# Splitting each weight unit on GpSimd in four column quarters

**Trace summary.** The page is one execution under the profiler, slowest core; times in us unless marked ns, Lnnn a source line. Parts: engine busy times, 40 slices in busy tenths (PEclk is TensorE's granted clock), DMA queues, the critical chain, the costliest instruction groups (busy, mean ns, idle before and its releaser), DMA issues.

```text
span 1478.7 us, 15808 instructions
## 1 busy us (share of the span) xinstructions
PE 1335.3 (90%) x6260; PEld 1064.5 (72%) x6260; DVE 770.3 (52%) x922; ACT 359.6 (24%) x627; POOL 805.6 (54%) x483
## 2 busy tenths in 40 slices
PE   3999996899999999999996558897959999999994
PEld 2777775778888888888774447655848888888883
DVE  7553444737744432135959883656276754441104
ACT  3123332212211211013252332335232221210001
POOL 6453333649766656686746031422376866655762
PEclk9999998999999999999998889897979999999997
DMA  5221110323333333333322012000203333322331
GB/s 209 83 88 43 43 59 28 114 71 100 100 90 96 97 93 98 98 115 102 103 78 71 2 50 64 15 29 15 86 29 114 100 92 95 99 82 90 98 87 57
DMA packets 35546, 117.67 MB, mean 80 GB/s; under 512 B 3952, under 2 KB 4464, under 8 KB 35344
## 3 DMA queue, kind: packets, MB, share of 16 engines
q1 hardware_dynamic: 34848, 115.18, 24.8%
q10 hardware_dynamic: 624, 1.47, 0.3%
HBM read 114.54 MB, written 2.10 MB: 79 GB/s over the span
## 4 chain that ended last, share of the span: by engine, by line
PE 76%; DVE 14%; POOL 4%; issue 3%; ACT 2%; DMA 1%; SPq 0%; DVEq 0%; POOLq 0%; ACTq 0%
PE PS L386 23%; PE PS L388 22%; PE PS L387 22%; POOL WL L347 2%; DVE LVS L1559 2%; PE PS L489 2%; DVE SAB L1589 1%; DVE ACC L1263 1%; POOL WH L344 1%; PE PS L509 1%; PE PS L785 1%; DVE TMP L1543 1%; DVE LVB L1559 1%; PE PS L500 1%; PE PS L770 1%
## 5 line engine op out<-in xcount | busy, mean ns | idle before, releaser
L344 POOL TENSOR_SCALAR WH<-RAW 128x1024 fp32r<-128x1024 f32 (+1 forms) x227 | 248.9, 1097 | 558.1 <-DMA RAW<-in_w 557.7
L347 POOL TENSOR_TENSOR WL<-RAW,WH 128x1024 fp32r<-128x1024 f32 (+1 forms) x227 | 523.9, 2308 | 18.9
L386 PE MATMUL PS<-AH,WH 128*128 128x512 f32 x928 | 374.2, 403 | 40.7 <-DVE AL L1253 22.8
L387 PE MATMUL PS<-AL,WH 128*128 128x512 f32 x928 | 365.7, 394 | 0.0
L388 PE MATMUL PS<-AH,WL 128*128 128x512 f32 x928 | 365.6, 394 | 0.0
L386 PEld LDWEIGHTS PS<-AH,WH 128*128 128x128 f32 x928 | 176.6, 190 | 96.7 <-issue 46.2
L388 PEld LDWEIGHTS PS<-AH,WL 128*128 128x128 f32 x928 | 176.8, 191 | 38.1
L387 PEld LDWEIGHTS PS<-AL,WH 128*128 128x128 f32 x928 | 177.1, 191 | 37.1 <-issue 1.9
L386 PE MATMUL PS<-SH,WH 128*128 128x512 f32 x352 | 136.9, 389 | 0.0
L387 PE MATMUL PS<-SL,WH 128*128 128x512 f32 x352 | 136.9, 389 | 0.0
L388 PE MATMUL PS<-SH,WL 128*128 128x512 f32 x352 | 136.9, 389 | 0.0
(11 more groups left out here) (267 smaller groups left out, 1832.2 us busy)
## 6 DMA issues: line engine op xcount, KB each, us to landing
RAW<-in_w SPq DMA_DIRECT2D x163, 512.0 KB, 3.5
RAW<-in_w SPq DMA_DIRECT2D x32, 384.0 KB, 3.0
RAW<-in_w SPq DMA_DIRECT2D x32, 320.0 KB, 2.9
X<-in_x SPq DMA_DIRECT2D x4, 512.0 KB, 8.3
BT<-in_bias SPq DMA_DIRECT2D x1, 2048.0 KB, 14.7
out<-X SPq DMA_DIRECT2D x8, 256.0 KB, 2.2
PIN<-in_p ACTq DMA_DIRECT2D x1, 512.0 KB, 3.4
SEL<-in_selectors ACTq DMA_DIRECT2D x1, 512.0 KB, 3.6
```

The costliest lines, as they stand in the source:

```text
L344: nc.gpsimd.tensor_scalar(WH[:, slot, 0:width], RAW[:, slot, 0:width], 1.0, 1.0, ALU.mult, ALU.mult).then_inc(s_hi, 1)
L347: nc.gpsimd.tensor_tensor(WL[:, slot, 0:width], RAW[:, slot, 0:width], WH[:, slot, 0:width].bitcast(F32), ALU.subtract).then_inc(s_split, 1)
L386: nc.tensor.matmul(o, lh, rh, start=start, stop=False)
L387: nc.tensor.matmul(o, lh, rl, start=False, stop=False)
```

**Old kernel.**

| | value |
|---|---|
| time, median of 3 runs | 1478.75 us (1478.51 to 1479.13) |
| profiled execution, its own time | 1480.55 us |
| span of the profiled execution | 1478.7 us |
| PE busy | 1335.3 us (90%) |
| DVE busy | 770.3 us (52%) |
| ACT busy | 359.6 us (24%) |
| POOL (GpSimd) busy | 805.6 us (54%), of which the copy (L344) 248.9 and the subtraction (L347) 523.9 |
| chain that ended last | PE 76%, DVE 14%, POOL 4% |
| GpSimd on that chain | six units between 271.60 and 296.85 us, eight between 1057.99 and 1087.66 us |

**Reference program.**

```python
def first_block(x, ...):
    h = rmsnorm(x, g_mix)
    z = h @ w_in                      # conv part, q, k, v
    ...                               # gated conv, dilated attention
    x = x + y @ w_out
    h = rmsnorm(x, g_ffn)
    gate = causal_dwconv3(h @ w_gate, ffn_conv_w, ffn_conv_b)
    x = x + (silu(gate) * (h @ w_up)) @ w_down      # D_FF = 2816
    ple_gate = sigmoid(rmsnorm(x, g_ple) @ w_ple_gate)
    return x + ple_gate * (p @ w_ple_proj)

def second_block(x, ...):
    mix = hybrid_mixer(rms_norm(x, pre), ...)       # mLSTM and gated linear attention, both directions
    x = x + rms_norm(mix, post)
    ff = (gelu(dwconv3(h @ w_gate, ...)) * (h @ w_up)) @ w_down
    return x + rms_norm(ff, fpost)
```

**Modification.** The copy and the subtraction of a unit are each made in four instructions of a quarter of the columns (256, 192 or 160 instead of 1024, 768 or 640), in turn: copy of a quarter, subtraction of that quarter, copy of the next. Each subtraction waits for its copy, so that `s_hi` counts four per unit. `s_split` is counted once, by the last subtraction, as before; nothing changes for PE or the DMA queue.

```diff
-                nc.gpsimd.tensor_scalar(WH[:, slot, 0:width], RAW[:, slot, 0:width], 1.0, 1.0, ALU.mult, ALU.mult
-                                        ).then_inc(s_hi, 1)
-                pool.wait_ge(s_hi, u + 1)
-                nc.gpsimd.tensor_tensor(WL[:, slot, 0:width], RAW[:, slot, 0:width],
-                                        WH[:, slot, 0:width].bitcast(F32), ALU.subtract).then_inc(s_split, 1)
+                for q in range(4):
+                    c = slice(q * width // 4, (q + 1) * width // 4)
+                    nc.gpsimd.tensor_scalar(WH[:, slot, c], RAW[:, slot, c], 1.0, 1.0, ALU.mult, ALU.mult
+                                            ).then_inc(s_hi, 1)
+                    pool.wait_ge(s_hi, 4 * u + q + 1)
+                    ins = nc.gpsimd.tensor_tensor(WL[:, slot, c], RAW[:, slot, c], WH[:, slot, c].bitcast(F32),
+                                                  ALU.subtract)
+                ins.then_inc(s_split, 1)
```

**Effect.** Slower: a run takes 1.6% more time than it did.

The changed kernel takes 1503.54 us (median of 4 runs, 1493.86 to 1504.4), the kernel before on the same chip 1478.63 us: a ratio of 1.0163, 95% interval [1.0124, 1.0203], about 25 us slower. Both kernels scatter: over all runs the kernel before took 1472.6 to 1486.9 us, the changed one 1493.9 to 1506.8 us. The profiled execution after is the quickest of its four, 1493.86 us with a span of 1492.1 us, 13.4 us over the span before.

A forecast was written before the change was run, and what follows sets the result against it. PE was taken to bound most of the kernel, with added GpSimd time free while it fits. The terms 16.5 + 5 + 2 - 18 gave +5 us: 1484 us, range 1466 to 1506.

The forecast's parts named there:

- Extra time per unit: Each 1,024-column GpSimd unit: six more instructions and three more copy waits cost 1.3 us, about 1.2 us after small overlaps.
- The two stretches on the path: Six units before the first gate/up units and eight from 1057.99 us: fourteen at 1.2 us add 16 to 17 us.
- Gate/up stages: GpSimd's units come near PE's 10.9 us per pair there; 2 us added.
- Down projections: Units grow from about 2.7 and 2.3 to 3.9 and 3.5 us, nearly level with PE's 4.1 and 3.4; 5 us added.
- VectorE's gains: Shorter waits for GpSimd: 6 to 9 us less at the start, 5 to 8 at decay levels, some 3 before; about -18.
- The 3 us forecast ahead of them: Before the mixer's decay levels: some 3 us less through shorter VectorE waits.
- The forecast's way to the other side: VectorE's shorter waits reach PE wherever VectorE leads (-28 us), down projections stay PE-bound: about 1467 us; faster by over 0.2%: 0.34.

**Why the direction was right and the size too small.**

**Main cause.** The changed kernel is about 25 us slower because GpSimd became the pacer of stages that PE had paced. Cutting each unit into quarters makes GpSimd's own time per 1,024-column unit 4.77 us instead of 3.50 us, and a 640-column unit 3.63 instead of about 2.3 us: six more instructions with a fixed part of about 0.15 us each, and three more waits of about 0.13 us each. Together with its waits for VectorE (1.7 us in a gate/up pair) that turns GpSimd from an engine with idle time into the pacer of the gate/up stages (two units every 11.23 us, PE needs 10.9) and the down projections (four units every 16.0 us in the first and 15.7 us in the second, PE needs 14.96). With quarters only where VectorE does not lead, the kernel took 1534.0 us, 55 us over the kernel before; with quarters only where it leads, 1456.5 us. And with the same eight instructions per unit, but the four copies first and one wait instead of four, it took 1461.9 us, and the gate/up and down stages were back at PE's pace.

**Which way.** A slight loss was forecast, 1484 us, as the sum of added GpSimd time and shorter VectorE waits. Measured: 1503.5 us, inside the range of 1466 to 1506 but near its upper end. The direction was called with a chance of only 0.52, so it was little more than even. The side that was mis-sized is the loss: 23.5 us were forecast and 46 to 47 us came in both profiles of the changed kernel (1493.9 and 1506.8 us). The gains, forecast at 18 us, were 33.5 us in the first and 19.6 us in the second. That the time stayed inside the range owes something to luck: gains of 14 us at the start, nearly twice those forecast there, covered part of the missed loss. The near match of 19.6 us with the forecast 18 is luck as well: 27 us were gained at the start and in the decay levels, and the rest of the mixer gave part of it back.

**Extra time per unit: right.** The forecast of 1.2 us from the widths' two rows came out as 1.27 us. The fixed parts read from a straight line through 1,024 and 640 columns (0.20 and 0.16 us) carried down to 256 columns: by that line a copy takes 0.41 us, and 0.40 to 0.41 were measured; a subtraction takes 0.72 us, and 0.74 were measured.

**The two stretches on the path: nearly right.** GpSimd's units were on the chain already before, six in a row ahead of the second norm and eight in a row after the mixer. 16 to 17 us were forecast for them, 19.1 us came (8.9 + 10.2). Fourteen units at 1.27 us are 17.8 us of it; the rest is not split up.

**Gate/up stages: the term that was furthest off, by 11.4 us.** The forecast said that GpSimd would come near PE's 10.9 us per pair and put 2 us on it. The pair took 11.23 us, 8 x 1.19 = 9.5 us of its own and 1.7 us in which it waits for VectorE's operations with both operands in SBUF, and the two stages lost 13.4 us. A pacer 0.3 us too slow in a pair loses that in each of the 22 pairs of a stage; "near" was not enough.

**Down projections: off by 9.2 us, with the waits left out.** Forecast were 3.9 and 3.5 us for the two sizes of unit, "nearly level" with PE, and 5 us. The quiet units took 4.00 and 3.62 us, and in the first down projection each group of four meets VectorE's two operations once, where one unit takes 4.76 us: 3.61 + 3.63 + 4.00 + 4.76 = 16.0 us against PE's 14.96. In the second a group takes 15.7 us. 14.2 us were lost. Two things were short in this term: the forecast sizes gave 14.8 us per group where the quiet units need 15.24, already over PE's 14.96, and the waits for VectorE, 0.76 us per group, were left out.

**VectorE's gains: right in kind, too small at the start and in the levels.** At the start VectorE makes an addition and a low-part operation in turn. 6 to 9 us were forecast there, for such a pair every 2.7 us; it came every 1.93 us, and 13.9 us were gained. I had added the durations of both engines. But VectorE's operations of 0.69 and 0.75 us held up a copy only by 0.44 us and a subtraction by 0.31 us; why less than their own length no run shows. A quiet quarter plus these, 1.19 + 0.75 = 1.94 us, is the measured pair, as 3.50 + 0.69 = 4.19 us was before. The mixer's decay levels gained 13.7 us instead of 5 to 8. The 3 us forecast ahead of them did not show in the changed kernel (+0.1 us to the fourth norm), but they were there: with quarters only where VectorE leads that stretch is 3.5 us shorter and the chain there is PE's, with quarters only elsewhere it is 6.6 us longer. In the changed kernel GpSimd holds 83.5% of the chain there, so its added time ate that gain too. What the mixer as a whole gained is less certain: 18.4 and 4.5 us in two profiles of the same changed kernel, 4.4 us with quarters only where VectorE leads and 13.8 us with the copies first, always with levels of 26 us. Of the 14 us between the two profiles of the changed kernel 12.5 lie in two stretches where PE ran its matmuls at a lower granted clock (1.00 against 0.89 ahead of the levels, 0.89 against 0.85 behind them); with quarters only where VectorE leads the stretch behind them took 179.7 us, also at 0.85. What lowers the clock stays open.

**The mechanism of the gain.** The addition into ACC takes 0.69 us when GpSimd is idle, and 2.88 us when it meets a whole subtraction of 2.71 us; products that read PSUM and SBUF take 0.69 us even while a GpSimd subtraction of 2.39 us runs. So an operation waits for the end of the GpSimd instruction and not for its unit, and quarters shorten that wait. The Trainium skill says the same in "SBUF — State Buffer", section "Who interferes with whom": a VectorE instruction with two SBUF inputs contends with a GpSimd instruction that reads SBUF, and "Issue order, not op shape, decides who blocks." The trace agrees: a copy that started 0.35 us behind a VectorE subtraction took 0.86 us instead of 0.41 us, and the addition above, which came behind GpSimd's subtraction, took 2.88 us instead of 0.69.

**The forecast's way to the other side** was that VectorE's gains carry through (28 us) while the down projections stay PE-bound, 1467 us. The changed kernel did not take it, but with the copies first, where the gate/up stages and the down projections did stay PE-bound, the kernel took 1461.9 us.

**What to carry to other kernels.**

When one engine's work is cut finer so that another gets at a shared resource sooner, price the cut by a straight line through two sizes in the trace, then add the time that each engine waits for the other, and compare the sum with the pacer's period in every stage, also in those far from the place meant: 0.3 us in 10.9 us are enough. Cut only where the other engine leads; here quarters in 37 of 227 units took 22.5 us off, quarters in all added 22 to 25. Or issue the independent pieces together and wait once: the same pieces in turn cost 38.6 us more. The two were not tried together.

**What was not expected of the hardware.**

- A wait for the engine's own last instruction costs GpSimd about 0.13 us (an estimate: 3.63 against 3.23 us for a unit with three waits more, copies and subtractions in turn). Only a gap of 0.08 to 0.09 us is seen in the timeline at such a wait; where there is none, the next instruction starts 0.03 to 0.05 us before the last one's end.
- Eight instructions per unit leave GpSimd 98.4% busy from 400 to 500 us with the copies first, and PE still sets the pace: a pair takes GpSimd 10.5 us there against PE's 10.9, and it pauses for a slot only later, at 634.9 us for the first time. In the changed kernel it is 94.1% busy there and sets the pace itself. The busy share contains waiting for VectorE and leaves out the gaps, so it did not tell which engine was the pacer; the chain of waits did.
- Shorter GpSimd instructions took 97 us off VectorE's busy time (770.3 to 673.2 us) with none of its own instructions changed: it was waiting.
